# Attention values' first half projected first, by pairs of token tile and slab, and kept in DRAM, with a new table of places for all engines

## Chip, cores and metric

One Trainium2 chip, all eight cores. Core c computes the 128 output rows of its own token tile; its input is the rows up to its own, shifted to the end of 1024, with zero rows in front, so that every core runs the same program over eight token tiles. The metric is device microseconds of the slowest core.

## What is computed

The reference, cut to what matters (x is 1024 x 1024 float32, one layer):

```python
h = rms_norm(x, norm_w)
qa, ka, va, za, qb, kb, vb, zb, ab, bb, gate = jnp.split(h @ w_in, split_points, axis=-1)
ya = diff_attention(qa, ka, va, ...) * silu(za)      # 4 heads, block-causal, two softmaxes
ob = gated_deltanet(qb, kb, vb, ab, bb, ...)         # short conv, decay, chunked delta rule
yb = rms_norm(ob, gdn_norm_w) * silu(zb)
merged = sigmoid(gate[0]) * (ya @ w_up_da) + sigmoid(gate[1]) * (yb @ w_up_gdn)
x = x + merged @ w_out
```

## The kernel before

**Stages.** The rows of x are loaded in eight tiles of 128 tokens (512 KB each), scaled by their inverse root mean square, transposed and multiplied by the norm weights; the result is kept in two parts, `h_hi` (rounded) and `h_lo` (the rest), for 1024 tokens. A weight slab is 128 x 512 (256 KB). It is rounded by ScalarE (`split_hi`) and its rest is taken by GpSimd for the first eight (`split_lo`, `POOL_SPLITS = 8`) and by VectorE for the others. Each projection of a half of the tokens is then 8 slabs x 4 banks x 3 matmuls of 512 columns (hi x hi, hi x lo, lo x hi), 96 matmuls.

**The main stream.** `ORDER` lists the jobs of TensorE; the place of a job is the number of matmuls ahead of it. KB and VB are keys and values of the delta rule by channels, KA and VA those of the attention by tokens, each in two halves of 512 tokens; `ab` the decay inputs, `kprep` the norms of keys, `kT` and `pT` transposes, `qB`, `qA`, `zB`, `zA`, `gate` the core's own tile, `PV`, `yA`, `yB`, `up` and `out` the end. Four PSUM banks form a ring (`BANK_RING`), so a job waits until ScalarE has copied out what was four banks earlier. KB0 stands first; VA0 stands at 648, behind KA1 and kT3.

**The table.** `AT` gives, for each engine and each kind of step, the place in the main stream (times ten) at which it stands. On TensorE a step is put into the stream at that place (`fill_to`); on the other engines the numbers only set the order of the steps, which wait on semaphores for what they need. The steps of the delta rule of eight tiles (`solve`, `update`, `ks` and others) stand in the table.

**The start.** SP loads x tiles 0 to 3, five slabs, x tiles 4 to 7 with three slabs between. Tiles 0 to 3 are scaled by VectorE (`scale_rows`, L1788 and L1790; the second halves of tiles 2 and 3 by ScalarE, L888), all four are transposed by channel block into eight banks (`transpose_x`, L1258), and each bank, 128 channels by 512 tokens, is rounded by ScalarE with the norm weight as the scale (`round_h`, L880) and its rest taken by VectorE (`rest_of_h`, L1796). `first_slabs` (L1302, L1307) begins KB0 in an order that follows the blocks; the other matmuls of jobs by channels are L1340 to L1344, those by tokens L1360 to L1364, those of `ab` L1384. Tiles 4 to 7 are transposed inside the stream (`rest_of_x`, the table's "PE x").

**Attention values.** ScalarE copies VA0's and VA1's banks to `v_tok` (L1168), which lies in the place of `kv` and so waits for the delta rule's tile 3 (`vnew_mm.at(3)`); `PV0` reads it. The first late slabs are loaded over the place of `h` of the first half, so their load waits until VA0 is done.

Of the kernel before, what the change touches and what calls it, by code (L numbers as in the profile page):

```python
# [46 lines left out]
FIRST_SLABS = 3  # L47
# [27 lines left out]
class Job:  # L75
# [3 lines left out]
    def __init__(self, kind, arg, start, units, slabs, banks):  # L79
# [9 lines left out]
ORDER = ["KB0", "ab", "VB0", "kprep0", "KB1", "VB1", "kprep1", "KA0", "zB", "kT0", "kT1", "kT2", "KA1", "kT3", "VA0", "qB", "kT7", "kT5",  # L89
         "kT4", "kT6", "qA", "qprep", "VA1", "kT8", "zA", "gate2", "yB", "pT0", "gate3", "pT1", "PV0", "upB", "PV1",  # L90
# [9 lines left out]
    "POOL lo": [613, 649],  # L100
    "POOL ab": [754],
    "POOL clear": [1321],
    "POOL kp": [2354, 4358, 8816],
    "POOL Vd": [3893, 4507, 5405, 7422],
    "POOL carry": [4141, 4441, 5123, 6085, 6790, 7123],
    "POOL s": [5138, 5358, 5443, 6012, 6717, 7063, 7253, 7375, 8205],
    "POOL late_lo": [8641, 8761, 9240, 9260, 9298, 9404, 9646, 9672, 9729, 9901, 9954, 10009, 10153, 10223, 10243, 10295, 10493, 10545,
        10808, 10896, 11102, 11251, 11307, 11373, 11541, 11620, 11688, 11767],
    "POOL own_lo": [9075],
    "POOL o_pow": [9174],  # L110
    "POOL yb_lo": [9838],
    "POOL a_pow": [10472, 10631, 10995, 11207],
# [4 lines left out]
    "ACT ab_w": [739],  # L117
    "ACT channels": [878, 914, 998, 1106, 2158, 2194, 2247, 2287, 3164, 3213, 3239, 3261, 4125, 4144, 4194, 4235],
    "ACT tap0": [949, 1033, 1141, 1189, 2229, 2268, 2454, 2724, 3275, 3648, 3682, 3708, 4168, 4214, 4315, 4474, 7748, 7770, 7866, 7899],
    "ACT tanh": [1083, 1310, 1683, 1893, 2431, 2579, 2884, 3005, 3839, 3920, 4033, 4138, 4601, 4631, 4948, 4992, 7777, 7958, 7959, 7976],  # L120
    "ACT ab": [1167, 1288],
    "ACT ab_tok": [1319],
    "ACT ab_exp": [1401],
    "ACT k_sq": [1551, 1941, 1986, 2009, 3987, 4068, 4102, 4183],
    "ACT cum": [1629],
    "ACT decays": [1916],
    "ACT kp_rows": [2320, 4294],
    "ACT kp": [2342, 4355, 8107],
    "ACT decay": [2346, 2656, 2814, 3039, 4434, 4607, 4873, 5511],
    "ACT quads": [2703, 2906, 2992, 3128, 4569, 4709, 5564, 5706],  # L130
    "ACT k_tail": [2729, 3602, 4149, 4768, 5137, 5470, 7094],
    "ACT v_in": [3324, 4082, 4340, 4902, 5350, 5741, 7648, 8502],
    "ACT Yc": [3825, 3885, 3993, 4259, 4431, 4802, 5365, 5435, 5452, 7125, 7398, 7637],
    "ACT Xd": [3871, 4464, 5440, 7510],
    "ACT Vc": [3977, 4012, 4654, 4842, 5443, 5651, 7484, 7773],
    "ACT v_new": [4047, 4356, 4971, 5227, 6257, 6867, 7908, 9000],
    "ACT s": [5118, 5134, 5178, 5371, 6378, 6408, 6452, 6489, 8084],
    "ACT s_sq": [5125, 5294, 5376, 5395, 6430, 6484, 6631, 6923, 8133],
    "ACT z": [5446, 9396],
    "ACT kT": [5478, 5500, 5539, 6522, 7787, 7841, 7952, 8043, 9186],  # L140
# [41 lines left out]
    "DVE tap": [981, 1015, 1049, 1078, 1112, 1169, 1224, 1304, 1649, 1687, 1825, 1859, 2250, 2271, 2299, 2321, 2328, 2545, 2679, 2728,  # L182
        2809, 2838, 2892, 2947, 3312, 3742, 3831, 3838, 3869, 3886, 3950, 3986, 4010, 4032, 4066, 4100, 4183, 4197, 4240, 4269, 4325,
# [145 lines left out]
def hybrid_block(nc, x, mask, norm_w, w_in, da_q_gain, da_k_gain, da_lambda, da_out_gain, conv_w,  # L329
                 gdn_a_log, gdn_dt_bias, gdn_norm_w, w_up_da, w_up_gdn, w_out, out):  # L330
    ctx = ExitStack()
    with ctx:
# [326 lines left out]
        def _(sp):  # L659
# [28 lines left out]
            for t in range(4):  # L688
                load_x(t)
# [1598 lines left out]
```

## Time and profile before

| | us |
|---|---|
| three timed runs | 377.5, 379.12, 379.25; median 379.12 |
| profiled execution | 379.14 |
| its span, slowest core (1) | 377.3 |
| cores, shortest to longest | 373.4 to 377.3 |
| TensorE busy | 364.0 |
| VectorE, ScalarE, GpSimd busy | 273.3, 231.5, 105.4 |

Spans run from the first to the last instruction of a core. A matmul's end is modelled, so matmuls overlap in the rows: from one 512-column matmul to the next in the stream it is about 0.23 us, though each row says 0.39.

### The profile page before, as it was taken

Reading aid. Unit: us, or ns where it says so; the run is one execution under the profiler, and the core shown is the slowest. Engines: PE = TensorE matmul, PEld = TensorE weight load, DVE = VectorE, ACT = ScalarE, POOL = GpSimd, SP = SyncE. Lnnn points to the kernel's source line nnn. Section 1 sums busy time; section 2 is a strip of 40 time slices with the busy share of each in tenths; the row PEclk is TensorE's granted clock in tenths of the full one; section 3 lists DMA queues with packets and bytes.
Section 4 is the critical chain, followed back from the end, with each engine's and each line's share of the span. In section 5 each row is a group of like instructions: output and inputs, shape, how many; then the busy total and the mean of one; then the engine's idle time right before and its main releaser. Section 6 shows DMA issues by size and latency. Waiting matters only on the chain.

```text
span 377.3 us, 7455 instructions; the slowest of 8 cores (373.4 to 377.3 us)
## 1 busy us (share of the span) xinstructions
PE 364.0 (96%) x2718; PEld 289.7 (77%) x2718; DVE 273.3 (72%) x691; ACT 231.5 (61%) x527; POOL 105.4 (28%) x91
## 2 busy tenths in 40 slices
PE   5799999999999999999999999999999998999986
PEld 5688668777787778888788888789888665778655
DVE  3585989569999797899867953615745279888785
ACT  2775763756856595766695262248832687996550
POOL 3463000030000215103320302530024355664652
PEclk9899999999999999999999999999999999999999
DMA  7973243522425033324715433338685388676881
GB/s 216 270 210 118 59 83 85 143 62 75 122 76 129 13 70 78 63 76 100 210 30 112 86 79 70 78 50 231 194 216 177 87 251 245 200 221 228 266 230 56
DMA packets 27307, 50.62 MB, mean 134 GB/s; under 512 B 3760, under 2 KB 4232, under 8 KB 27272
## 3 DMA queue, kind: packets, MB, share of 16 engines
q1 hardware_dynamic: 26056, 48.04, 47.6%
q10 hardware_dynamic: 1216, 2.12, 2.4%
q8 instruction: 21, 0.34, 0.4%
q14 instruction: 14, 0.11, 0.2%
HBM read 49.61 MB, written 0.54 MB: 133 GB/s over the span
## 4 chain that ended last, share of the span: by engine, by line
PE 80%; DVE 10%; DMA 4%; ACT 2%; issue 2%; POOL 0%; SPq 0%; DVEq 0%; ACTq 0%
PE PS L1360 8%; PE PS L1364 8%; PE PS L1362 8%; PE PS L1340 5%; PE PS L1344 5%; PE PS L1342 5%; PE PS L1419 4%; PE PS L1409 3%; DMA kv<-in_x 2%; PE PS L1396 2%; PE PS L1384 2%; DMA w_late<-in_w_in 2%; PE PS L1258 2%; PE PS L1621 2%; PE PS L1468 2%
## 5 line engine op out<-in xcount | busy, mean ns | idle before, releaser
L855 ACT ACTIVATE w_hi<-w_raw 128x512 fp32r<-128x512 f32 x61 | 38.0, 628 | 24.4 <-PE PS L1364 19.9
L2005 DVE TENSOR_TENSOR w_lo<-w_raw,w_hi 128x512 fp32r<-128x512 f32 x56 | 38.2, 690 | 15.0 <-ACT w_hi L855 14.9
L758 POOL TENSOR_TENSOR w_late_lo<-w_late,w_late_hi 128x512 fp32r<-128x512 f32 x28 | 39.1, 1407 | 31.7 <-ACT w_late_hi L863 31.6
L1364 PE MATMUL PS<-w_hi,h_lo 128*128 128x512 f32 x112 | 44.6, 398 | 0.0
L1360 PE MATMUL PS<-w_hi,h_hi 128*128 128x512 f32 x112 | 44.6, 398 | 0.0
L1362 PE MATMUL PS<-w_lo,h_hi 128*128 128x512 f32 x112 | 44.3, 395 | 0.0
L832 POOL TENSOR_TENSOR s_r<-s_ss,neg_half 128x8 f32<-128x8 f32 x9 | 17.0, 1884 | 76.1 <-DVE s_ss L1951 76.0
L1868 DVE SCALAR_TENSOR_TENSOR kv<-pre,half_conv,kv 128x512 f32<-128x512 f32 x48 | 35.3, 748 | 2.1 <-ACT kv L959 1.6
L863 ACT ACTIVATE w_late_hi<-w_late 128x512 fp32r<-128x512 f32 x56 | 32.2, 624 | 7.2 <-DMA w_late<-in_w_in 4.4
L2011 DVE TENSOR_TENSOR w_late_lo<-w_late,w_late_hi 128x512 fp32r<-128x512 f32 x28 | 27.2, 996 | 7.6 <-ACT w_late_hi L863 7.6
L1340 PE MATMUL PS<-h_hi,w_hi 128*128 128x512 f32 x68 | 27.4, 403 | 0.4 <-DVE w_lo L2005 0.4
L1344 PE MATMUL PS<-h_hi,w_lo 128*128 128x512 f32 x68 | 27.5, 405 | 0.0
L1342 PE MATMUL PS<-h_lo,w_hi 128*128 128x512 f32 x68 | 27.1, 398 | 0.0
L1360 PEld LDWEIGHTS PS<-w_hi,h_hi 128*128 128x128 f32 x112 | 21.1, 188 | 4.8 <-issue 0.8
L1364 PEld LDWEIGHTS PS<-w_hi,h_lo 128*128 128x128 f32 x112 | 21.1, 188 | 4.1
L1362 PEld LDWEIGHTS PS<-w_lo,h_hi 128*128 128x128 f32 x112 | 21.1, 188 | 4.1
L784 POOL TENSOR_TENSOR V<-VX,quad_of 128x1024 f32<-128x1024 f32 x4 | 8.3, 2086 | 42.2 <-DVE VX L2202 42.2
L1340 PE MATMUL PS<-h_hi,w_early 128*128 128x512 f32 x48 | 19.3, 403 | 0.0
L1342 PE MATMUL PS<-h_lo,w_early 128*128 128x512 f32 x48 | 19.3, 402 | 0.0
L1344 PE MATMUL PS<-h_hi,w_early 128*128 128x512 f32 x48 | 19.0, 395 | 0.0
L1796 DVE SCALAR_TENSOR_TENSOR h_lo<-PS,vec,h_hi 128x512 fp32r<-128x512 f32 x16 | 11.5, 747 | 6.2 <-ACT h_hi L880 6.1
L790 POOL TENSOR_TENSOR Sg<-S,egl 128x512 f32<-128x512 f32 x6 | 7.2, 1202 | 30.4 <-DVE S L2214 20.7
(324 smaller groups left out, 924.5 us busy)
## 6 DMA issues: line engine op xcount, KB each, us to landing
w_raw<-in_w_in SPq DMA_DIRECT2D x92, 256.0 KB, 3.7
w_late<-in_w_in SPq DMA_DIRECT2D x18, 512.0 KB, 5.8
kv<-in_x SPq DMA_DIRECT2D x8, 512.0 KB, 8.6
w_late<-in_w_out SPq DMA_DIRECT2D x8, 512.0 KB, 6.2
grow<-g_dram ACTq DMA_DIRECT2D x8, 256.0 KB, 3.7
w_late<-in_w_up_gdn SPq DMA_DIRECT2D x4, 512.0 KB, 8.2
w_late<-in_w_up_da SPq DMA_DIRECT2D x4, 512.0 KB, 5.4
key_mask<-in_mask SPq DMA_DIRECT2D x1, 512.0 KB, 5.2
```

Of the source, the lines that this page charges most:

```text
L758: pool.tensor_tensor(late_lo(s), place, late_hi(m).bitcast(F32), ALU.subtract).then_inc(late_lo_ready.sem, 1)
L855: act.activation(hi, place, ACT.Copy).then_inc(w_hi_ready.sem, 1)
L863: act.activation(late_hi(m), place, ACT.Copy).then_inc(late_hi_ready.sem, 1)
L1340: pe.matmul(bank, hi[:, cols], h_hi[:, k, toks], start=k == 0, stop=False)
L1342: pe.matmul(bank, hi[:, cols], h_lo[:, k, toks], start=False, stop=False)
L1344: mm = pe.matmul(bank, lo[:, cols], h_hi[:, k, toks], start=False, stop=k == NK - 1)
L1360: pe.matmul(bank, h_hi[:, k, toks], hi, start=k == 0, stop=False)
L1362: pe.matmul(bank, h_hi[:, k, toks], lo, start=False, stop=False)
L1364: mm = pe.matmul(bank, h_lo[:, k, toks], hi, start=False, stop=k == NK - 1)
L1868: dve.scalar_tensor_tensor(out=dst, in0=window(tap), scalar=half_conv[:, channel, tap:tap + 1], in1=dst, op0=ALU.mult, op1=ALU.add).then_i ...
L2005: dve.tensor_tensor(lo, slab_place(s)[0], hi.bitcast(F32), ALU.subtract).then_inc(w_lo_ready.sem, 1)
L2011: dve.tensor_tensor(late_lo(s), slab_place(s)[0], late_hi(m).bitcast(F32), ALU.subtract).then_inc(late_lo_dve_ready.sem, 1)
```

## The change

VA0 moves to the head of `ORDER`, ahead of KB0; behind KA1 the order is now kT3, qB, kT4, qA, kT5, kT6, kT7, qprep, VA1. VA0 is computed by `first_tokens` in pairs of a token tile t and a slab k (`FIRST_PAIRS`), three matmuls each, with h stationary. For this h of the first half is made tile by tile: the norm weights are spread over two PSUM banks by eight transposes (`norm_row`), the scaling of tiles 0 to 3 multiplies by them in the same VectorE instruction, a tile is turned in two groups of four transposes (`turn_tile`), rounded by ScalarE and its rest taken by VectorE (`round_tile`, `rest_of_tile`). Tiles 1 to 3 are turned inside the stream, behind 7, 23 and 32 of its matmuls. Loads of x and slabs alternate. ScalarE no longer scales rows; GpSimd splits slabs 0 to 7 with its powers between them. The four banks of VA0 are copied to the place of `U` (not yet used), stored to `v_dram`, and loaded back to `v_tok` by one DMA on SP's queue after the last early slab and ahead of the late ones. The late slabs' first load waits for KA0. `AT` is new as a whole; the solves of the delta rule, for one, stand at 498, 517, 586, 622, 727, 768, 851 and 897 (before: 404, 419, 488, 522, 625, 686, 790, 890).

```diff
-ORDER = ["KB0", "ab", "VB0", "kprep0", "KB1", "VB1", "kprep1", "KA0", "zB", "kT0", "kT1", "kT2", "KA1", "kT3", "VA0", "qB", "kT7", "kT5",
-         "kT4", "kT6", "qA", "qprep", "VA1", "kT8", "zA", "gate2", "yB", "pT0", "gate3", "pT1", "PV0", "upB", "PV1",
+ORDER = ["VA0", "KB0", "ab", "VB0", "kprep0", "KB1", "VB1", "kprep1", "KA0", "zB", "kT0", "kT1", "kT2", "KA1", "kT3", "qB", "kT4", "qA",
+         "kT5", "kT6", "kT7", "qprep", "VA1", "kT8", "zA", "gate2", "yB", "pT0", "gate3", "pT1", "PV0", "upB", "PV1",
...
-    "PE x": [640, 642, 644, 646, 700, 720, 740, 760],
-    "PE solve": [4040, 4190, 4880, 5220, 6250, 6860, 7900, 8900],
+    "PE x": [1100, 1101, 1102, 1103, 1130, 1200, 1201, 1202],
+    "PE solve": [4980, 5171, 5860, 6220, 7270, 7680, 8510, 8970],
+    "PE turn": [70, 230, 320],
...
+FIRST_PAIRS = [(0, 0), (0, 1), (0, 2), (1, 0), (1, 1), (1, 2), (0, 3), (1, 3), (0, 4), (1, 4), (2, 0), (2, 1), (2, 2), (2, 3), (2, 4),
+               (3, 0), (3, 1), (3, 2), (3, 3), (3, 4), (0, 5), (1, 5), (2, 5), (3, 5),
+               (0, 6), (0, 7), (1, 6), (1, 7), (2, 6), (2, 7), (3, 6), (3, 7)]
...
+            for t, slabs in enumerate([(0,), (1, 2), (3, 4), (5,), (6,), (7,), (), (8,)]):
                 load_x(t)
+                for s in slabs:
+                    load_slab(s)
...
+            sp.wait_ge(v_stored.sem, v_stored.at(3))
+            sp.wait_ge(vnew_mm.sem, vnew_mm.at(3))
+            sp.dma_start(v_tok[:, 0:4, :], v_dram.ap().rearrange("t p n -> p t n")).then_inc(v_back.sem, 16)
...
+            def take_v(t):
+                act.wait_ge(bank_done.sem, bank_done.at(JOBS["VA0"].banks[t]))
+                act.activation(v_first[:, t, :], PS[:, bank_of(JOBS["VA0"].banks[t]), :], ACT.Copy).then_inc(bank_free.sem, 1)
+                act.wait_ge(bank_free.sem, bank_free.at(JOBS["VA0"].banks[t]))
+                act.dma_start(v_dram.ap()[t], v_first[:, t, :]).then_inc(v_stored.sem, 16)
+
+            split_hi(0)
+            square_rows(1)
+            split_hi(1)
+            round_tile(0, 0)
+            round_tile(0, 1)
+            split_hi(2)
+            round_tile(1, 0)
+            split_hi(3)
+            round_tile(1, 1)
+            split_hi(4)
+            square_rows(3)
...
+            def turn_tile(t):
+                if t > 0:
+                    pe.wait_ge(x_scaled.sem, x_scaled.at(t + 1))
+                for m in range(2):
+                    if t == 0:
+                        pe.wait_ge(x_scaled.sem, x_scaled.at(m))
+                    else:
+                        pe.wait_ge(h_lo_ready.sem, h_lo_ready.at(2 * (t - 1) + m))
+                    for j in range(4):
+                        mm = pe.transpose(bank4(4 + m)[:, j, :], x_in[:, t, (4 * m + j) * P:(4 * m + j + 1) * P], ident[:, :])
+                    mm.then_inc(xT_ready.sem, 1)
...
+            def first_tokens(job):
+                for i, (t, k) in enumerate(FIRST_PAIRS):
...
+                    pe.matmul(bank, h_hi[:, k, toks], hi, start=first, stop=False)
+                    yield
+                    if (t, k // 4) not in begun:
+                        pe.wait_ge(h_lo_ready.sem, h_lo_ready.at(2 * t + k // 4))
+                    pe.matmul(bank, h_lo[:, k, toks], hi, start=False, stop=False)
+                    yield
+                    if ("slab", k) not in begun:
+                        pe.wait_ge(w_lo_ready.sem, w_lo_ready.at(n))
+                    mm = pe.matmul(bank, h_hi[:, k, toks], lo, start=False, stop=last)
...
+            square_rows(0)
+            mean_square(0)
+            scale_rows(0)
+            mean_square(1)
+            scale_rows(1)
+            rest_of_tile(0, 0)
+            square_rows(2)
+            mean_square(2)
+            rest_of_tile(0, 1)
+            rest_of_tile(1, 0)
+            scale_rows(2)
+            rest_of_tile(1, 1)
```

## Rows read from the trace of the kernel before

**Rows 1.** The page, part 1: busy us, share of the span, instructions

```profile
PE 364.0 (96%) x2718; PEld 289.7 (77%) x2718; DVE 273.3 (72%) x691; ACT 231.5 (61%) x527; POOL 105.4 (28%) x91
```

**Rows 2.** Waits of TensorE over the span: total, times, longest

```profile
PE PS L1526 <- DMA h_own<-in_norm_w: 3.9, 1, 3.9
PE PS L1258 <- DVE kv L1788: 2.6, 1, 2.6
PE PS L1460 <- DVE prob_c L1995: 1.1, 1, 1.1
...
PE PS L1580 <- DVE U L2130: 0.2, 1, 0.2
```

**Rows 3.** The cores: span and mean granted clock

```profile
core 0: 374.7 us, clock 1.000
core 1: 377.3 us, clock 0.994
```

**Rows 4.** The timeline, TensorE, core 1: start, duration, line

```profile
9.47 1.09 PE L1258 MATMUL PS<-ident,kv 128*128 128x128 f32 x8
...
16.93 0.77 PE L1302 MATMUL PS<-h_hi,w_hi 128*128 128x512 f32 x1
...
43.50 0.39 PE L1384 MATMUL PS<-h_hi,ab_w 128*16 128x512 f32 x1
...
50.91 0.39 PE L1340 MATMUL PS<-h_hi,w_early 128*128 128x512 f32 x1
```

**Rows 5.** The timeline, TensorE, core 0

```profile
48.88 0.39 PE L1384 MATMUL PS<-h_lo,ab_w 128*16 128x512 f32 x1
```

**Rows 6.** Windows of 4 us, five engines' busy us; then granted clock, DMA share, GB/s

```profile
0.00:4.00 4.00, 0.14 (x1) 0.17 (x1) 0.00 (x0) 1.49 (x2) 1.94 (x13) 1.00 0.49 178
4.00:8.00 4.00, 4.00 (x20) 3.94 (x21) 2.44 (x6) 1.15 (x2) 0.55 (x1) 1.00 1.08 231
8.00:12.00 4.00, 2.77 (x23) 2.39 (x22) 1.08 (x3) 1.41 (x3) 0.65 (x2) 1.00 0.92 234
12.00:16.00 4.00, 2.59 (x17) 2.59 (x18) 2.59 (x7) 3.15 (x7) 2.65 (x3) 0.82 1.00 337
16.00:20.00 4.00, 4.00 (x17) 3.46 (x17) 3.12 (x6) 4.00 (x8) 3.10 (x3) 0.75 0.92 196
```

**Rows 7.** The timeline, the first steps on VectorE, GpSimd and ScalarE

```profile
4.94 1.23 DVE L1765 CUSTOM_DVE_ANT_0 sq_junk<-kv 128x1024 f32<-128x1024 f32 x1 [0.64 <-DMA kv<-in_x]
...
6.51 0.55 POOL L762 TENSOR_TENSOR row_r<-row_ms,neg_half 128x1 f32<-128x1 f32 x1 [3.32 <-DVE row_ms L1777]
...
7.10 0.75 DVE L1790 TENSOR_SCALAR kv<-kv,row_r 128x1024 f32<-128x1024 f32 x1 [0.74 <-POOL row_r L762]
...
10.49 1.06 ACT L873 ACTIVATE sq_junk<-kv 128x1024 f32<-128x1024 f32 x1 [2.69 <-DMA kv<-in_x]
```

**Rows 8.** Groups by line, 0 to 40 us: busy, mean ns

```profile
L880 ACT ACTIVATE h_hi<-PS,vec 128x512 fp32r<-128x512 f32 x16 | 10.4, 695 | 4.7 <-PE PS L1258 4.7
...
L1796 DVE SCALAR_TENSOR_TENSOR h_lo<-PS,vec,h_hi 128x512 fp32r<-128x512 f32 x16 | 11.5, 747 | 6.2 <-ACT h_hi L880 6.1
```

**Rows 9.** The timeline at 22.6 us, GpSimd beside VectorE

```profile
22.60 1.29 POOL L752 TENSOR_TENSOR w_early<-w_raw,w_early 128x512 fp32r<-128x512 f32 x1
...
22.67 1.77 DVE L1790 TENSOR_SCALAR kv<-kv,row_r 128x1024 f32<-128x1024 f32 x1
```

**Rows 10.** The timeline, the first late slab rounded (ScalarE) and used (TensorE)

```profile
285.74 1.15 ACT L863 ACTIVATE w_late_hi<-w_late 128x512 fp32r<-128x512 f32 x2 [1.47 <-DMA w_late<-in_w_in]
...
306.04 0.79 PE L1419 MATMUL PS<-w_late_hi,w_hi 128*128 128x512 f32 x1
```

**Rows 11.** Windows 200 to 281 us, and two groups by line

```profile
200.00:281.00 81.00, 81.00 (x658) 69.20 (x658) 46.74 (x143) 39.70 (x89) 16.16 (x10) 1.00 0.52 120
...
L2107 DVE SCALAR_TENSOR_TENSOR r_in<-PS,token_scalars,v_in 128x128 f32<-128x128 f32 x12 | 3.4, 345 | 3.9 <-ACT v_in L1020 3.9
...
L832 POOL TENSOR_TENSOR s_r<-s_ss,neg_half 128x8 f32<-128x8 f32 x9 | 17.0, 1884 | 76.1 <-DVE s_ss L1951 76.0
```

More of the change, by code:

```diff
@@ L1243, in _ @@
                 timed("ACT", "s", range(len(S_TILES))), timed("ACT", "s_sq", range(len(S_TILES))),
[L1244 removed]
+                timed("ACT", "v", [("VA1", t % 4, t) for t in range(4, NT)]), timed("ACT", "kT", KT_ORDER),
                 timed("ACT", "z", ("zB", "zA")), timed("ACT", "gate", GATE_ORDER), timed("ACT", "pT", range(HEADS)),
@@ L1293, in late_slab @@
                 return late_hi(m), late_lo(s)
-            def first_slabs(job, toks):
-                def high(c, k):
-                    pe.wait_ge(w_hi_ready.sem, w_hi_ready.at(SLABS[job.slabs[k]].split))
-                    pe.wait_ge(h_lo_ready.sem, h_lo_ready.at(max(c, k)))
-                    hi, bank = split_place(SLABS[job.slabs[k]].split)[0], bank_for(job.banks[c])
-                    for part in (h_hi, h_lo):
-                        pe.matmul(bank, hi[:, c * P:(c + 1) * P], part[:, k, toks], start=k == 0 and part is h_hi, stop=False)
-                        yield
-                def low(c, k):
-                    lo = split_slab(job.slabs[k])[1]
-                    mm = pe.matmul(PS[:, bank_of(job.banks[c]), :], lo[:, c * P:(c + 1) * P], h_hi[:, k, toks], start=False, stop=False)
-                    if c == HEADS - 1:
+            def first_tokens(job):
+                last_of = {k: max(i for i, pair in enumerate(FIRST_PAIRS) if pair[1] == k) for k in range(NK)}
+                assert sorted(last_of.values()) == list(last_of.values())
+                begun = set()
+                for i, (t, k) in enumerate(FIRST_PAIRS):
+                    n, bank, toks = SLABS[job.slabs[k]].split, PS[:, bank_of(job.banks[t]), :], cols_of(t)
+                    hi, lo, _ = split_place(n)
+                    first, last = ("tile", t) not in begun, k == NK - 1
+                    if ("slab", k) not in begun:
+                        pe.wait_ge(w_hi_ready.sem, w_hi_ready.at(n))
+                    if (t, k // 4) not in begun:
+                        pe.wait_ge(h_hi_ready.sem, h_hi_ready.at(2 * t + k // 4))
+                    pe.matmul(bank, h_hi[:, k, toks], hi, start=first, stop=False)
+                    yield
+                    if (t, k // 4) not in begun:
+                        pe.wait_ge(h_lo_ready.sem, h_lo_ready.at(2 * t + k // 4))
+                    pe.matmul(bank, h_lo[:, k, toks], hi, start=False, stop=False)
+                    yield
+                    if ("slab", k) not in begun:
+                        pe.wait_ge(w_lo_ready.sem, w_lo_ready.at(n))
+                    mm = pe.matmul(bank, h_hi[:, k, toks], lo, start=False, stop=last)
+                    if last:
+                        mm.then_inc(bank_done.sem, 1)
+                    elif i == last_of[k]:
@@ L1309, in low @@
                         mm.then_inc(w_used.sem, 1)
+                    begun |= {("tile", t), ("slab", k), (t, k // 4)}
                     yield
-                for step in range(HEADS):
-                    for k in range(min(step, FIRST_SLABS)):
-                        yield from high(step, k)
-                    if step < FIRST_SLABS:
-                        for c in range(step + 1):
-                            yield from high(c, step)
-                    for k in range(min(step, FIRST_SLABS)):
-                        for c in range(HEADS):
-                            if max(c, k + 1) == step:
-                                yield from low(c, k)
@@ L1827, in _ @@
             scale_rows(7)
-            for n in range(NK, 2 * NK):
-                rest_of_h(n)
+            split_lo(8)
+            split_lo(9)
+            split_lo(10)
+            split_lo(11)
+            for k in range(4):
+                rest_of_h(k)
+            split_lo(12)
+            rest_of_h(4)
+            rest_of_h(5)
+            split_lo(13)
+            rest_of_h(6)
+            rest_of_h(7)
             dve.wait_ge(lam_loaded.sem, 16)
```

468 lines of the change are left out of this document (217 added, 251 removed), and 48 rows, old and new, of the table AT.

## The prediction

> **What bounds the kernel now.** I read the page's busy shares first, then TensorE's waits, then the cores, then the first 50 us instruction by instruction. The page gives TensorE 96% of the span, VectorE 72% and ScalarE 61% [rows 1]. In the list of its waits the reader is to see how little there is to win behind the opening: 3.9 us for the norm weights and 2.6 us for the scaled rows of x lie before the first real matmul; of the seven lines below them the first has 1.1 us, in the tail, and the last 0.2, and they come to 3.3 us [rows 2]. So the time is the moment at which the real matmuls begin, plus a stream of them (0.23 us from one 512-column matmul to the next) that hardly stops. The cores view says the same: core 1 is the last, 2.6 us behind core 0 [rows 3], and most of that is already there at the start. On core 1 the first real matmul stands at 16.93 us, the first of `ab` at 43.50 and the first of VB0 at 50.91 [rows 4]; on core 0 the last of `ab` stands at 48.88 [rows 5], on core 1 one matmul ahead of 50.91, at 50.68: 1.8 us of those 2.6. On core 1 the granted clock was 0.82 of full between 12 and 16 us, after TensorE had stood idle for 2.6 us [rows 2, 6].
>
> **The start, part by part.** After the change 96 matmuls of VA0 run ahead of KB0, pair by pair, and 24 transposes of tiles 1 to 3 run among them. I work out when VA0 ends.
> Loads: the core had moved 0.71 MB by 4 us, 1.64 by 8, 2.57 by 12 and 3.92 by 16 (the GB/s times 4 us, summed, [rows 6]). A tile of x is 0.52 MB, a slab 0.26. In the new order x0 is through at 0.52 MB, w0 0.79, x1 1.31, w1 1.57, w2 1.84, x2 2.36, w4 2.88, x3 3.41. Today x2 (1.57 MB, moved by 7.7 us) was first used at 10.49, a lag of 2.8 us, and x0 at 4.94 [rows 7]; I take 1.9 us for x1 (moved by 6.6, lands at 8.5), 2.5 for w1 (10.2), 2 for x3 (16.5).
> VectorE, tile 0: squares 1.3, mean 0.15, GpSimd's power ends at 7.06 [rows 7]. The scaling becomes an operation with a PSUM operand, in two halves; the nearest row has 0.747 for such a half [rows 8], so 7.9 and 8.6, and two groups of four transposes (0.13 each: 8 in 1.09, [rows 4]) end at 8.4 and 9.1.
> ScalarE: ahead of the first rounding its order has the squares of tile 1 (1.06 [rows 7] and 0.19 for reading the sum, from 8.5, so 9.8) and the rounding of w1 (from 10.2, 10.9). So the first rounded half tile is there at 10.9 + 0.7 = 11.6 [rows 8], and with it the first real matmul, 5.3 us ahead of today's.
> VectorE, tile 1: mean at 9.9, power 10.8, scaling of 1024 elements 1.4 (twice 0.7; today 0.75, [rows 7]) until 12.2, and only then the low part of tile 0, 0.75, at 13.0: the second matmul waits for it. So the 5.3 us shrink to about 4.
> From 13.0: 95 matmuls at 0.23 = 21.9; 24 transposes at 0.13 = 3.1; tile 1 is turned at 14.3 but its low part comes behind the squares of tile 2 (1.3) and tile 0's other half, at 16.3, where TensorE has done only tile 0's first three pairs (15.2): 1.1 of waiting. VA0 ends at 39.1. Tiles 2 and 3 then arrive ahead of their use (scaled at 17.7 and 21.1, used from 19.4 and 22.5). Slabs 5 to 7 wait for their ring place until pair (3, 0) and then go through GpSimd at 1.3 each, with powers of 0.55 between [rows 7, 9]; they are just in time.
> Behind it KB0 takes 22.1 and, as today, 4.5 for its 32 transposes and waits (43.50 - 16.93 - 22.1), and `ab` 7.4 [rows 4]: VB0 begins at 39.1 + 34.0 = 73.1. Today VB0 begins at 50.91, and VA0's 22.1 comes later: 73.0. **The start is worth +0.1 us** on core 1. Where did 5.3 us go? 1.4 and 1.1 into waits for VectorE, 3.1 into transposes that today lie ahead of the first matmul. Bounds: if VectorE kept up from the first pair, 11.6 + 22.1 + 3.1 = 36.8, 2.3 us better; if the clock is low until about 18 us, some 2 us worse (rival C).
>
> One rule bears on the new scaling. Today a scaling of 1024 elements took 0.75 us alone [rows 7] and 1.77 us where a GpSimd split had begun 0.07 us before it [rows 9].
> The Trainium skill's page "SBUF — State Buffer" (the rules on the shared port pair) says that VectorE and GpSimd lock each other out of that pair for a whole instruction when VectorE runs in a two-port mode, and that an operation with one SBUF operand outside those modes doesn't contend; the trace agrees for the first half. By that rule the new scalings of tiles 0 to 3, whose other operand lies in PSUM, would stay at 1.4, and those of tiles 4 to 7 would still be held up.
> None of this is in the sum, since tiles 4 to 7 have until matmul 110 of the stream.
>
> **What moves at no cost.** ScalarE's four copies of VA0's banks were there before (0.6 each); now they stand behind the end of VA0, where KB0's first matmuls need three banks at once: the last is free about 0.8 us after VA0's end, its first use is 9 matmuls (2.1 us) in. The four stores (1.05 MB) leave on ScalarE's queue at 35 to 40 us, when the opening's loads are through and KB0's slabs 8 to 12 are in their ring; if they met a slab that is waited for, they would hold it up by at most their own 4 us (1.05 MB at about 250 GB/s, from [rows 6]). The load back (1.05 MB) stands on SP's queue ahead of the late slabs, whose first are rounded at 285.74 today and used at 306.04 [rows 10]: it makes them 4 us later, inside 20 us of slack. Its waits (the stores, v_new of tile 3) are over by 180 us. The new GpSimd order has its powers between splits, counted above.
>
> **The middle.** Up to kT3 the same jobs and the same delta-rule steps follow each other as today, 96 matmuls later: the solves of tiles 0 to 4 stand at 498, 517, 586, 622 and 727, against 404, 419, 488, 522 and 625. Behind KA1 the 22.1 us of VA0 are gone, and tiles 5 to 7 close up (768, 851, 897; today 686, 790, 890). In that stretch, 200 to 281 us, VectorE was busy 46.7 us and ScalarE 39.7 of 81 [rows 11]. In 59 us the same work is 79% and 67%. It fits, but with little room where steps are in a row: the solve of tile 5 stands 6 matmuls (1.4 us) behind tile 4's state product, and between them VectorE has four operations of 0.345 [rows 11], so it is late by some 0.5 us; and VA1's four banks wait for ScalarE, whose order now has kT5 to kT7, the q squares and two weight roundings in a row (each 0.6), another 0.5. KA1's first key tile has 34 matmuls (7.8 us) for bank copies, squares, a sum, a power on GpSimd of 1.9 [rows 11] and a scaling: without the power seven steps of 0.6 to 0.8, some 5 us, so 6.9, and no wait. I take **+1.0 us**. Bounds: 0, and +5 (rival B).
>
> **The tail** keeps its order of jobs. Its waits come to 2.0 us, the longest 1.1 [rows 2]; a new table can move them by 1 either way: 0.
>
> **The sum**, against the profiled execution's own 379.14 (span 377.3, 1.8 outside it; the median of the three timed runs is 379.12, so no correction): 379.1 + 0.1 + 1.0 + 0 = **380.2 us**. What a measurement of this kernel can tell from no change is about 0.5%, 1.9 us; so this is a forecast of no measurable change.
>
> **Rivals.**
> A, the start pays. VectorE keeps up (loads land 1 us earlier than I took, or the waits for low parts overlap the transposes), VA0 ends at 36.8, and no wait is added later: 379.1 - 2.3 = 376.8. And the slowest core may gain more: today core 1 is last mostly because it began late, and a start that hangs on one tile of x, not four, may spread less; then 375.5. For it: TensorE's wait for the rows of the first four tiles is 2.6 us, and none later is half as long [rows 2]. Against: the order of VectorE's work puts tile 1's scaling ahead of tile 0's low part. Chance 0.23.
> B, the cover between KA1 and VA1 is gone. VectorE's idle time in 200 to 281 us is 34.3 us, and 22.1 of it goes. It decides from the point at which more than 12.2 us of it was forced by the order (waits for bank copies, state products, GpSimd's powers). If half was, 17.2 - 12.2 = 5.0 us late, TensorE standing at tile 5's and 6's solves and at the kT jobs: 384.2. For it: every step of the chain crosses from TensorE to another engine and back. Against: the solves of tiles 0 and 1 stand 15 matmuls apart today without a wait, and 5 to 7 are 46 and more apart. Chance 0.20.
> C, the clock. After the change TensorE idles from 9.2 to 11.6 us and again for tile 1. Core 1 lost 1.8 us against core 0 with its clock at 0.82 and then 0.75 up to 20 us [rows 4 to 6], and core 0's mean clock was 1.000 [rows 3]. If the last core runs its first pairs at the low level, it loses about 2 more: 382.2. Against: the waits hide part of it.
> The Trainium skill's page "TensorE: Matmul & The Clock Gate" (the two states) gives 1.2 GHz for an idle array and 2.4 for a busy one; the trace's drop to half agrees, and by that rule more idle time at the start speaks for C.
> Chance 0.15.
> The forecast: 0.42.
>
> **How the numbers follow.** Faster by over 0.5% is A and a little of the forecast's own spread: 0.24. Slower by over 0.5% (above 381.0) is B, C and the upper edge of the forecast: 0.38. Within 0.5%: 0.38. The likeliest case's own range is 378 to 382. The range that should hold 8 in 10 takes in most of A and C and the price of B: 376.0 to 385.0.
>
> **What would show each step.** The first matmul of VA0 near 11.6 us and its second near 13.0; the last near 39; VB0's first near 73; a granted clock below 1 before 18 us on more cores than two (C). In the waits of TensorE between 200 and 281 us: under 1.5 us in all (forecast), near 5 (B). Wrong would be a first matmul before 10 us or after 14, VA0 ending outside 36.5 to 41.5, or new waits in the tail above 2 us.

## The result, and the profile after

The changed kernel takes **383.57 us** (median of four runs, 381.82 to 387.79) where the kernel before takes 379.19 (377.5 to 379.62). Compared by fast runs alone (387.79 is a slow one: the cores of one die, or of both, at a lower granted clock and some per cent longer), the ratio is 1.0095, with a 95% interval of 1.0059 to 1.0131. The kernel is slower, by about twice what I had said a measurement can tell from no change. The forecast was 380.2 us, "no measurable change" its likeliest case; the time lies inside the range of 376.0 to 385.0, in the part that belonged to rival C.

The profiled execution took 381.82 us, with a span of 379.3 on the slowest core, core 4, and 2.5 outside it. The first part of its page and the cores (span, mean granted clock) answer to [rows 1, 3]:

```profile
PE 365.7 (96%) x2710; PEld 290.3 (77%) x2710; DVE 279.9 (74%) x691; ACT 229.2 (60%) x523; POOL 103.6 (27%) x91
```

```profile
core 0: 379.0 us, clock 0.991
core 1: 376.5 us, clock 0.995
...
core 4: 379.3 us, clock 1.000
```

TensorE is as busy as before, and the last core is another one: core 1, last before at 377.3, is now 0.8 us shorter, and cores 0, 2, 4 and 6 are the long ones. So the cores have to be read one by one. I took five moments from the timeline of each core: the first real matmul, the last of `ab`, the last of kprep1, the first of the scores and the last of the output (the start of each). Their means over eight cores, in us:

| | first real | `ab` ends | kprep1 ends | scores | end |
|---|---|---|---|---|---|
| before | 15.8 | 49.3 | 139.2 | 300.8 | 371.8 |
| before, VA0's 22.1 us moved to the front | 15.8 | 71.4 | 161.3 | 300.8 | 371.8 |
| after | 11.6 | 74.7 | 162.8 | 303.3 | 374.2 |

Against the second row the changed kernel loses 3.3 us up to the end of `ab`, gets 1.8 back by kprep1, loses 1.0 between kprep1 and the scores, and 0.1 less is spent behind them: 2.4 us in all, and on the slowest core 2.0 (379.3 against 377.3); the other 0.7 us of the profiled executions' 2.7 lie outside the span. (In both the 1.8 and the 1.0 there are 1.3 us of work that changed its side of kprep1, as shown further down.) **The loss is made in the first 42 us.** This is TensorE there on core 4 (start, duration, line; in brackets the wait ahead), which answers to [rows 4]:

```profile
8.28 1.97 PE L1283 MATMUL PS<-ident,kv 128*128 128x128 f32 x8 [0.91 <-DVE kv L1798]
...
12.07 0.77 PE L1332 MATMUL PS<-w_hi,h_hi 128*128 128x512 f32 x1 [1.39 <-ACT h_hi L885]
13.71 0.79 PE L1336 MATMUL PS<-w_hi,h_lo 128*128 128x512 f32 x1 [0.88 <-DVE h_lo L1808]
14.31 0.63 PE L1340 MATMUL PS<-w_lo,h_hi 128*128 128x512 f32 x1
14.73 0.63 PE L1332 MATMUL PS<-w_hi,h_hi 128*128 128x512 f32 x1
...
16.44 1.91 PE L1283 MATMUL PS<-ident,kv 128*128 128x128 f32 x8
...
19.00 0.42 PE L1332 MATMUL PS<-w_hi,h_hi 128*128 128x512 f32 x1
19.26 0.40 PE L1336 MATMUL PS<-w_hi,h_lo 128*128 128x512 f32 x1
...
22.27 1.03 PE L1283 MATMUL PS<-ident,kv 128*128 128x128 f32 x8
...
37.69 0.50 PE L1340 MATMUL PS<-w_lo,h_hi 128*128 128x512 f32 x1 [1.10 <-POOL w_lo L759]
...
42.17 0.40 PE L1360 MATMUL PS<-h_hi,w_early 128*128 128x512 f32 x1
```

The reader is to see the steps between starts: 0.42 to 0.43 us from one matmul to the next at 14.3, 0.23 to 0.26 from 19.0 on; and eight transposes in 1.91 us at 16.44, 1.03 at 22.27. From 13.7 on, 5.3 us of real work go at half pace. On core 4 that is no fall: tile 0's transposes at 8.28 took 1.97 us already, and it had not yet worked at the full pace at all. The other seven cores were faster there (1.27 to 1.74 us for the same eight) and slow again at the second matmul, behind the pause of 1.7 to 2.7 us for the first rounded half tile. Core 0:

```profile
8.10 1.32 PE L1283 MATMUL PS<-ident,kv 128*128 128x128 f32 x8 [0.71 <-DVE kv L1798]
...
11.56 0.77 PE L1332 MATMUL PS<-w_hi,h_hi 128*128 128x512 f32 x1 [1.92 <-ACT h_hi L885]
```

On core 2 the windows say so outright (busy us of five engines, then granted clock, DMA share, GB/s; [rows 6] of before had 0.82 and 0.75 on core 1):

```profile
8.00:12.00 4.00, 2.07 (x10) 1.54 (x10) 1.23 (x4) 2.83 (x6) 2.06 (x3) 0.64 1.01 323
12.00:16.00 4.00, 3.02 (x6) 2.10 (x7) 3.97 (x6) 0.96 (x2) 2.63 (x3) 0.50 1.03 354
16.00:20.00 4.00, 4.00 (x16) 3.41 (x15) 2.00 (x4) 2.44 (x5) 1.46 (x2) 0.58 1.01 257
20.00:24.00 4.00, 4.00 (x24) 3.35 (x23) 2.42 (x5) 1.67 (x4) 1.81 (x3) 1.00 0.95 327
```

0.50 is the lower of the two levels, 1.2 GHz against 2.4. In the profile before, the mean granted clock of 8 to 20 us was below 1 on two cores of eight (0.86); after, on seven (0.57 to 0.86), and on the eighth, core 4, the column says 1.00 while the steps above say half.

TensorE's waits on core 4 (us in total, times, longest), which answer to [rows 2]:

```profile
PE PS L1555 <- POOL tri L748: 2.6, 1, 2.6
PE PS L1360 <- ACT pre L968: 1.7, 2, 1.0
PE PS L1332 <- ACT h_hi L885: 1.4, 1, 1.4
PE PS L1340 <- POOL w_lo L759: 1.1, 1, 1.1
...
PE PS L1336 <- DVE h_lo L1808: 0.9, 1, 0.9
```

Two are new and lie behind the start: 1.1 us for slab 7's low part at 37 us, and 1.7 us (0.4 on the odd cores) for ScalarE's copies of KB1's banks at 127 to 130 us.

### The profile page after: what moved, and what is told of

The parts are those of the page before. It is cut to its first block, busy times and chain, and to the rows that moved or that the text cites. A ratio compares the mean times of both kernels' runs of the same rounds, so it can differ in the third digit from the quotient of the medians.

```text
span 379.3 us, 7418 instructions; the slowest of 8 cores (376.4 to 379.3 us)
## 1 busy us (share of the span) xinstructions
PE 365.7 (96%) x2710; PEld 290.3 (77%) x2710; DVE 279.9 (74%) x691; ACT 229.2 (60%) x523; POOL 103.6 (27%) x91
## 4 chain that ended last, share of the span: by engine, by line
PE 86%; DVE 4%; DMA 4%; POOL 2%; issue 1%; ACT 1%; SPq 0%; DVEq 0%; ACTq 0%
PE PS L1360 6%; PE PS L1362 6%; PE PS L1364 6%; PE PS L1380 6%; PE PS L1382 6%; PE PS L1441 6%; PE PS L1384 6%; PE PS L1431 3%; DMA kv<-in_x 2%; PE PS L1728 2%; PE PS L1638 2%; PE PS L1406 2%; PE PS L1418 2%; PE PS L1492 2%; PE PS L1340 2%; PE PS L1447 2%
## 5 line engine op out<-in xcount | busy, mean ns | idle before, releaser
L1380 PE MATMUL PS<-w_hi,h_hi 128*128 128x512 f32 x88 | 35.7, 406 | 0.0
L1384 PE MATMUL PS<-w_hi,h_lo 128*128 128x512 f32 x88 | 35.0, 397 | 0.0
L1382 PE MATMUL PS<-w_lo,h_hi 128*128 128x512 f32 x88 | 34.8, 396 | 0.0
L1360 PE MATMUL PS<-h_hi,w_early 128*128 128x512 f32 x56 | 23.1, 412 | 0.0
L1364 PE MATMUL PS<-h_hi,w_early 128*128 128x512 f32 x56 | 22.4, 400 | 0.0
L1362 PE MATMUL PS<-h_lo,w_early 128*128 128x512 f32 x56 | 22.3, 398 | 0.0
L1384 PEld LDWEIGHTS PS<-w_hi,h_lo 128*128 128x128 f32 x88 | 16.6, 188 | 3.3
L1382 PEld LDWEIGHTS PS<-w_lo,h_hi 128*128 128x128 f32 x88 | 16.6, 188 | 3.0
L1380 PEld LDWEIGHTS PS<-w_hi,h_hi 128*128 128x128 f32 x88 | 16.6, 188 | 3.0
L865 ACT ACTIVATE w_early<-w_raw 128x512 fp32r<-128x512 f32 x22 | 13.6, 627 | 7.7 <-PE PS L1364 5.7
L1360 PEld LDWEIGHTS PS<-h_hi,w_hi 128*128 128x128 f32 x72 | 13.5, 188 | 5.2 <-ACT pre L968 1.4
```

The costliest lines, as they stand in the source:

```text
L865: act.activation(hi, place, ACT.Copy).then_inc(w_hi_ready.sem, 1)
L1360: pe.matmul(bank, hi[:, cols], h_hi[:, k, toks], start=k == 0, stop=False)
L1362: pe.matmul(bank, hi[:, cols], h_lo[:, k, toks], start=False, stop=False)
L1364: mm = pe.matmul(bank, lo[:, cols], h_hi[:, k, toks], start=False, stop=k == NK - 1)
L1380: pe.matmul(bank, h_hi[:, k, toks], hi, start=k == 0, stop=False)
L1382: pe.matmul(bank, h_hi[:, k, toks], lo, start=False, stop=False)
```

## The experiments

Where one chip carries the comparison, its own time of the kernel before is given. The means over cores are read as in the table above, from one profiled execution of each kernel. Where kernels are alike up to `ab` these means agree within 0.1 us (74.7, 74.7 and 74.8 in the changed kernel, g_nostore and d_nofill; 73.6 twice in a_fill and a2_fill), though they come from several chips.

**a_fill and a2_fill: more spare matmuls at the start.** In the PE block, and in `first_tokens` behind the first matmul:

```
-            keep_streaming(4)
+            keep_streaming(6)
             turn_tile(0)
-            keep_streaming(1)
+            keep_streaming(7)
...
+                    if i == 0:
+                        keep_streaming(2)
```

> The changed kernel with more spare matmuls on TensorE at the start: six instead of four ahead of the transposes of tile 0, seven instead of one behind them, two more between the first and the second real matmul. Nothing else moves. Clock theory (the stop-and-go work from 8 to 16 us leaves TensorE at 1.2 GHz, so that some nine 512-column matmuls go 0.43 us apart and the eight transposes of tile 1 take 1.9 us instead of 1.0): the real matmuls behind 13.7 us go 0.23 us apart on most cores, the last matmul of ab comes some 2.5 us earlier than in the changed kernel (mean of eight cores there 74.6 us, so near 72), and the time falls from 383.6 to about 381. Rival (the clock is low but the data paces the start; waits for VectorE and ScalarE take the place of slow matmuls): ab ends within 0.7 us of 74.6, new waits for h_lo, w_hi or kv between 14 and 20 us, time within 1 us of 383.6.

On this chip the first four cores ran at a mean clock of 0.96 to 0.99 with every kernel, the one before included, so none of its times is used: only the first 75 us are. `ab` ends at 73.6 instead of 74.7. Core 4, where every step from 11 us on is now the fast one:

```profile
7.88 1.31 PE L1283 MATMUL PS<-ident,kv 128*128 128x128 f32 x8 [0.62 <-DVE kv L1800]
9.03 1.73 PE L1554 MATMUL PS<-ident 128*128 128x128 f32 x14
11.31 0.47 PE L1332 MATMUL PS<-w_hi,h_hi 128*128 128x512 f32 x1 [0.55 <-ACT h_hi L885]
11.62 0.60 PE L1554 MATMUL PS<-ident 128*128 128x128 f32 x4
12.96 0.50 PE L1338 MATMUL PS<-w_hi,h_lo 128*128 128x512 f32 x1 [0.73 <-DVE h_lo L1810]
13.30 0.39 PE L1342 MATMUL PS<-w_lo,h_hi 128*128 128x512 f32 x1
13.53 0.40 PE L1332 MATMUL PS<-w_hi,h_hi 128*128 128x512 f32 x1
...
16.01 0.66 PE L1283 MATMUL PS<-ident,kv 128*128 128x128 f32 x4 [0.95 <-DVE h_lo L1810]
```

The half pace is gone here and on five other cores, and it had hidden something: TensorE reaches tile 1's second group of transposes early and waits 0.95 us for the low part of tile 0. That is why 1.1 us comes of it and not 2.5. On cores 3 and 5 the steps of 0.43 us came back behind the second matmul, in spite of the spare ones; VA0 ended there at 41.2 and 40.9, and at 39.95 to 40.2 on the four cores with the full pace and a first matmul at about the same time (11.3 to 11.7). So within one execution the half pace is worth 0.7 to 1.2 us net. Both theories hold a part.

> The kernel of a_fill again, the changed kernel with more spare matmuls at the start and nothing else, because the chip of that run held its first four cores at a mean clock of 0.965 to 0.985 in every kernel, so that its time says little. There the mean over eight cores of the end of ab was 73.6 us against 74.7 in the changed kernel (74.7 also without the stores). If this is the half pace, ab ends at 73.6 again and the time is 0.5 to 1.2 us below 383.5; if it was the chip, ab ends near 74.6 and the time is 383.5.

`ab` ends at 73.6: the same again, again with the low clock left on two cores (0 and 6). The time is 384.53 us against 384.6 before on that chip, a ratio of 1.002 (0.9992 to 1.0048), where the changed kernel had 1.0095 on another. The end of `ab` accounts for 1.1 us, 0.3%; that the ratio fell by more may be the chip, which held the kernel before back too. The expected absolute times can't be compared for the same reason.

**d_nofill: no spare matmul at all** (all three calls of `keep_streaming` taken out).

> The changed kernel without any spare matmul at the start. Clock theory: TensorE is still at 1.2 GHz when the real matmuls begin, on all eight cores, and stays there about as long as on the slowest core of the changed kernel (to 19 us) or longer; ab ends 0.5 to 1.5 us later (mean 75.1 to 76.1), time 384 to 385. Rival (spare matmuls don't matter, only the data does): ab ends within 0.3 us of 74.6 and the first real matmul is a little earlier, time 383.6 or less.

`ab` ends at 74.8, 0.1 later than with them. The clock theory's 0.5 to 1.5 us did not come: the changed kernel's few spare matmuls bought next to nothing, in all likelihood since the pause behind tile 0's transposes (1.4 us and more without work) remained with them.

**b_pool: GpSimd's order.**

```
             split_lo(5)
-            row_pow(5)
             split_lo(6)
-            row_pow(6)
             split_lo(7)
+            row_pow(5)
+            row_pow(6)
             row_pow(7)
```

> The changed kernel with GpSimd's list in another order: the low parts of slabs 5, 6 and 7 one behind the other, and the powers of tiles 5, 6 and 7 behind them instead of between them. In the changed kernel TensorE waits 1.1 us at 36 us for slab 7's low part. Theory that this wait is on the path: it goes, ab ends 1.1 us earlier (mean near 73.5), time about 382.5, as tiles 5 to 7 have until 45 us to be scaled. Rival (tiles 5 to 7 become late instead): the wait comes back as one for kv at the transposes of the second half near 45 us, ab ends within 0.3 us of 74.6.

`ab` ends at 73.1, 1.6 us earlier, and no wait for `kv` at 45 us took its place. 1.1 of it is the wait, which is gone on all eight cores. The rest isn't the edit's: on core 4 the half pace lasted 4.8 us behind the second matmul in this execution, 5.3 in the changed kernel's. The rows of GpSimd in the changed kernel (core 4) show what stood between slab 5's low part at 30.75 and slab 7's at 36.38, two powers and two waits for them:

```profile
30.75 1.30 POOL L759 TENSOR_TENSOR w_lo<-w_raw,w_hi 128x512 fp32r<-128x512 f32 x1 [1.03 <-ACT w_hi L865]
33.35 0.55 POOL L769 TENSOR_TENSOR row_r<-row_ms,neg_half 128x1 f32<-128x1 f32 x1 [1.30 <-DVE row_ms L1790]
33.87 1.30 POOL L759 TENSOR_TENSOR w_lo<-w_raw,w_hi 128x512 fp32r<-128x512 f32 x1
35.86 0.55 POOL L769 TENSOR_TENSOR row_r<-row_ms,neg_half 128x1 f32<-128x1 f32 x1 [0.69 <-DVE row_ms L1790]
36.38 1.26 POOL L759 TENSOR_TENSOR w_lo<-w_raw,w_hi 128x512 fp32r<-128x512 f32 x1
```

**e_order: VectorE's and ScalarE's order in the opening.** VectorE's part:

```
             scale_rows(0)
+            square_rows(1)
             mean_square(1)
-            scale_rows(1)
             rest_of_tile(0, 0)
-            square_rows(2)
-            mean_square(2)
+            scale_rows(1)
             rest_of_tile(0, 1)
+            mean_square(2)
```

> The changed kernel with the opening's order of VectorE and ScalarE changed: ScalarE rounds both halves of tile 0 ahead of any squares and of slab 1's rounding; VectorE takes the squares of tile 1 (ScalarE those of tile 2) and forms the low part of tile 0's first half ahead of the scaling of tile 1. My prediction's step says that 1.4 us is lost at the second matmul and 1.1 at tile 1, for VectorE's order. If so the first real matmul comes near 10 us (11.6 mean in the changed kernel), the second near 11.9 (13.7 on the slowest core), and ab ends 1 to 2 us earlier, time about 382. Rival (clock theory above): TensorE only starts its slow phase earlier; what is gained at the first matmul is lost in more matmuls at 0.43 us or in waits for slab 1, and ab ends within 0.5 us of 74.6.

The first real matmul comes at 9.3, 2.3 us earlier; `ab` ends at 72.8, 1.9 earlier. On core 4 the second matmul stands at 10.67, earlier than the 11.9 expected, and then the next thing is missing: slab 2 (0.80 us, at 13.27), and behind that pause the steps are long again:

```profile
8.61 0.47 PE L1332 MATMUL PS<-w_hi,h_hi 128*128 128x512 f32 x1
10.67 0.51 PE L1336 MATMUL PS<-w_hi,h_lo 128*128 128x512 f32 x1 [1.59 <-DVE h_lo L1808]
...
13.27 0.77 PE L1332 MATMUL PS<-w_hi,h_hi 128*128 128x512 f32 x1 [0.80 <-ACT w_hi L865]
13.83 1.91 PE L1283 MATMUL PS<-ident,kv 128*128 128x128 f32 x8
```

**h_start: all of these together**, with `rest_of_tile(0, 0)` moved on, ahead of `square_rows(1)`, and `rest_of_tile(0, 1)` ahead of `scale_rows(1)`, and 6, 2 and 1 spare matmuls.

> Everything found for the opening at once: GpSimd's three low parts in a row, VectorE's low part of tile 0's first half ahead of the squares of tile 1 (which it takes over from ScalarE), its second half ahead of the scaling of tile 1, ScalarE's roundings of tile 0 ahead of all squares, and more spare matmuls (six ahead of tile 0's transposes, two behind, one between the first two real matmuls). Theory that the start is lost to three separate things (TensorE at half pace, VectorE's order, slab 7's low part): their gains add, ab ends near 70.5 us (mean of eight cores; 74.6 in the changed kernel), the last matmul of VA0 near 37.5. But what is won is partly given back behind KB1: the chain of the decay rows' load (grow), VectorE's gam, ScalarE's gam stands ahead of the copies of KB1's banks on ScalarE, and the wait of TensorE there (0.4 to 1.7 us in the changed kernel) grows to 2 us or more; time 380 to 381.5 where the changed kernel takes 383.6. Rival (that wait doesn't grow with an earlier start, it was the chip's doing in the last runs): time near 379.5.

`ab` ends at 71.3 (0.8 later than expected, 3.4 earlier than in the changed kernel, and level with the 71.4 of before): the gains don't add to 4.6, as they share pauses; a low clock still shows on five cores between 12 and 18 us. The time is **379.84 us against 379.25** before on this chip, a ratio of 1.0017 (0.9993 to 1.004): no different from before. So an opening with no change to the idea repairs nearly all of it; how much each of the three parts gives inside it wasn't taken apart. The wait behind KB1 did grow, from a mean of 0.9 us over the cores to 1.3, with 2.2 on core 4; ScalarE there:

```profile
122.58 0.63 ACT L1011 ACTIVATE gam<-gam 128x512 f32<-128x512 f32 x1 [2.10 <-DVE gam L2128]
...
124.40 0.58 ACT L968 ACTIVATE pre<-PS 128x512 f32<-128x512 f32 x1
124.99 1.27 ACT L1086 ACTIVATE u_quad<-U 32x128 f32<-32x128 f32 x4
...
126.40 0.58 ACT L968 ACTIVATE pre<-PS 128x512 f32<-128x512 f32 x1
```

ScalarE stands for 2.1 us at `gam`, which waits for VectorE, which waits for the load of the decay rows (1.68 us; issue to landing 3.1 to 6.7 us on this core, 3.1 to 4.1 on core 0, which waits 0.4 us). The bank copies are queued behind it, and the four quads stand between the first copy and the second. Behind these waits the granted clock of core 4 was 0.72 over 126 to 132 us as well. The rival for that wait falls, though the time came out close to its 379.5.

**g_nostore: no stores of VA0's rows, no load back**.

> The changed kernel without the four stores of VA0's rows to DRAM and without the load back (2.1 MB of traffic less; the PV job then reads stale rows). My prediction's step: they cost nothing, as they leave when the opening's loads are through and come back inside 20 us of slack. Then ab ends within 0.3 us of 74.6, the time from the scores' first matmul to the end stays at 70.9 us, and the time at 383.6. Rival (the stores disturb the slab loads at 38 to 45 us, or the load back makes the late slabs late): ab ends 0.5 us or more earlier, or the stretch behind the scores gets shorter by 0.5 us or more.

`ab` ends at 74.7, scores to end takes 70.9, the time is 383.44 us (ratio 1.011, 1.0064 to 1.0157, against 379.25). PV0 then reads stale rows and the result is false; the other steps are as they were. The round trip through DRAM costs nothing that these two numbers show. It is also the changed kernel's loss measured once more, on h_start's chip.

**i_quads and j_dlo: places in the middle.**

```
-    "ACT quads": [3570, 3880, 4000, 4160, ...
+    "ACT quads": [3570, 3880, 4000, 4255, ...
```

> The same as the run before it in this list, and on ScalarE the four copies of U's quads of tile 3 behind all four copies of KB1's banks instead of behind the first. Theory (ScalarE's order decides how long TensorE waits behind KB1 for its banks): the second and the later of the waits for the bank copies go, 1 to 1.3 us; the first, behind the decays, stays; time 1 us less than the run before. Rival (the solve of tile 3 becomes late by as much, and TensorE waits there, near 145 us): no gain.

> The same as the run before it, and on VectorE two low parts of slabs (places 3790 and 3820) ahead of the operation that waits for the decay rows of tile 2. Theory: the wait of TensorE for w_lo or w_early near 112 us (0.5 to 0.8 us on six of the last run's cores) goes, time 0.5 us less. Rival: the wait comes from the slabs' loads, not from VectorE's order, and stays.

380.74 us (1.0032, 1.0003 to 1.0061) and 379.99 (1.002, 1.0001 to 1.004): nothing won. In i_quads the wait behind KB1 fell from a mean of 1.3 us to 0.6, and one of 0.9 to 1.3 us for VectorE's low parts appeared near 137 us, presumably as VectorE begins the column steps of the solve later; in j_dlo the wait near 112 us went, as expected of the place, and that one stayed (core 4):

```profile
PE PS L1362 <- DVE w_lo L1824: 1.3, 2, 1.1
```

**k_best, l_nospare, m_pool1: those low parts one step earlier too.**

```
-    "DVE lo": [..., 4450, 4660, ...
+    "DVE lo": [..., 4350, 4555, ...
```

> The opening of h_start with five more spare matmuls ahead of slab 1's low part, where TensorE stood idle for 1.5 to 2.0 us and fell to half pace behind it on the cores that show it; in the middle the two moves of j_dlo, and two more low parts of VectorE (places 4450 and 4660, for which TensorE waited 0.2 and 1.0 us) one step earlier between the column steps. Theory (what is left of the loss is TensorE's half pace at 12 to 17 us and places in two engines' lists): ab ends near 70.3 us (mean of eight cores; 71.3 in h_start), the waits for w_lo behind 130 us go, time 377.5 to 378.5, so below the kernel before (379.2). Rival (the slowest core is set by when the decay rows' load lands, not by places): waits of 1 us and more for bank copies or slabs come back elsewhere between 110 and 140 us, time 379.5 or more.

> The run before it in this list with no more spare matmuls than the changed kernel has (four ahead of tile 0's transposes, one behind). Clock theory: TensorE drops to half pace again at the pause for slab 1's low part, ab ends 0.8 to 1.5 us later than in k_best (near 71.5), time 1 us more. Rival (with VectorE's new order the pause is over before the half pace costs anything): same as k_best within 0.3 us.

> The k_best kernel with GpSimd's low part of slab 1 ahead of the power of tile 1 (and two spare matmuls there, not five). The pause at the third matmul of pair (0, 1) gets some 0.5 us shorter, but tile 1 is scaled 0.7 us later. If TensorE's supply is limited by slab 1 alone, ab ends 0.5 us earlier than in k_best; if it is limited by tile 1 and slab 2 (the next data), ab ends at the same time or up to 0.5 us later.

All three fail: 393.1 us (ratio 1.0222, 1.0177 to 1.0267), 389.07 (1.0123) and 389.77 (1.0162), against 384.6 before on this chip. The low parts are in time now, and the solve is not: TensorE waits once for `VX`, which VectorE makes at the end of the solve's column steps, 1.8 us on all cores of the latter two and on six of k_best. k_best, core 0, VectorE's timeline and then TensorE's:

```profile
142.06 0.42 DVE L2217 TENSOR_TENSOR VX<-v_diag,even_odd 128x256 f32<-128x256 f32 x1
142.52 0.45 DVE L2225 STREAM_TRANSPOSE VX<-VX 128x256 f32<-128x256 f32 x1
```

```profile
143.02 0.72 PE L1670 MATMUL PS<-VX,U 32*32 32x16 f32 x64 [1.81 <-DVE VX L2225]
...
147.96 0.63 PE L1368 MATMUL PS<-h_hi,w_lo 128*128 128x512 f32 x1
148.39 0.63 PE L1364 MATMUL PS<-h_hi,w_hi 128*128 128x512 f32 x1
```

```profile
144.00:146.00 2.00, 2.00 (x69) 1.32 (x67) 1.97 (x5) 0.47 (x2) 0.00 (x0) 0.81 0.53 136
146.00:160.00 14.00, 14.00 (x129) 10.53 (x128) 9.88 (x17) 7.47 (x15) 1.89 (x1) 0.50 0.09 20
```

The granted clock of core 0 is 0.81 in 144 to 146 us, 0.50 from 146 to 160, and 0.71 in 160 to 164; kprep1 ends at 169.7 there. Core 2 has the same wait of 1.8 us and keeps 1.00 from 20 to 280 us; its kprep1 ends at 160.7, though its `ab` ended only 1.1 us earlier. From the end of `ab` to that of kprep1 core 2 takes 88.3 us, the five cores with the low clock 92.7 to 98.8. l_nospare shows the same: the wait of 1.8 us on all eight cores, a low clock from 143 us on for 11 to 18 us on five of them, which take 93.5 to 96.9 us, and 88.2 to 88.8 on the three others. **So a pause of 1.8 us was followed by 4 to 10 us of loss on five cores of eight, in either kernel.** In a2_fill, on k_best's chip, and in h_start, i_quads and j_dlo, none of which waits over 1.1 us there, no core has a low clock between 132 and 280 us. That the pause is the cause rests on this; e_order speaks for caution, as three of its cores fell to half pace at about 150 us behind pauses of 1.2 us and less. What spares the other cores isn't shown. All this is slower than either theory had it.

What k_best was to tell about the five more spare matmuls is lost in this. Its `ab` ended at 73.2, later than in h_start, but 0.7 us of that is there at the first real matmul already (10.1 against 9.4), where the two kernels are alike. A low clock at 13 to 19 us shows on six of its cores, on seven in l_nospare, on five in h_start: five more spare matmuls did not end it. l_nospare, with the few of the changed kernel, ends `ab` at 71.8, 1.4 us before k_best, where the clock theory had it 0.8 to 1.5 behind and the rival level: neither held. m_pool1, at 72.2, lies between; it differs from k_best in two things at once.

## Where the prediction held and where it failed, by its own steps

- *Loads and the first real matmul at 11.6.* Measured 11.6 on the mean, 11.0 to 12.1. Right. So is the reading that VectorE's order would hold up the second one: 13.2 on the mean (12.7 to 13.75), predicted 13.0.
- *From 13.0: 95 matmuls at 0.23, 24 transposes at 0.13, and 1.1 of waiting; VA0 ends at 39.1.* **This is the step that failed.** VA0 ended (KB0 began) at 42.17 on core 4, past the edge at which I had said the forecast would be wrong (41.5), and at 40.6 on core 1. The price of 0.23 holds from 19.0 us on. Between 13.71 and 19.00 there are eight matmuls and eight transposes, 2.8 to 2.9 us at the fast steps; they took 5.3. The terms: +0.7 the second matmul, +2.4 half pace, +1.1 slab 7, -1.1 for tile 1's wait, which the slow stretch swallowed: 3.1 of 3.1. Of these the prediction had the half pace only as its rival C, and slab 7's wait not at all.
- *Slabs 5 to 7 "just in time".* Missed: 1.1 us late. I had named the powers between them and the 1.3 each, and not added them up against pairs of 0.7 us. b_pool won 1.6 us with it.
- *KB0 and `ab`: 34.0 us from VA0's end to VB0.* 33.4 on core 4 (42.17 to 75.53). VB0 began at 73.98 on core 1, where I had forecast 73.1, and at 75.53 on core 4. I priced core 1 because it had been the last; the half pace lasted longest elsewhere. A forecast for the slowest of eight has to ask which core becomes the slowest.
- *Stores, load back: nothing.* Right, g_nostore. *Tail: 0.* Right: 71.0 before, 70.9 after.
- *The middle: +1.0.* The number came out, 1.0 between kprep1 and the scores, but by luck: the late steps that I had added up to it aren't there. No wait of 0.2 us or more shows on core 4 in 200 to 281 us (B would have needed 5), though VectorE was busy 60.5 us of 81 and ScalarE 52.3, against 46.7 and 39.7 [rows 11]. The 1.0 is work that changed its side of kprep1: eight matmuls of tile 1's solve (about 0.9 us) and four transposes of tile 2's values (about 0.4) stood ahead of kprep1's last matmul before and stand behind it now. Core 0, before (138.94) and after (163.44):

```profile
136.81 1.05 PE L1621 MATMUL PS<-r_in,V 128*128 128x128 f32 x8
137.70 0.60 PE L1609 MATMUL PS<-ident,kv 128*128 128x128 f32 x4
```

```profile
164.62 1.16 PE L1638 MATMUL PS<-r_in,V 128*128 128x128 f32 x8
...
169.27 0.60 PE L1626 MATMUL PS<-ident,kv 128*128 128x128 f32 x4
```

These 1.3 us are in the 1.8 gained ahead of kprep1 too. Without them the two stretches are 0.5 and 0.3 us shorter than before, in spite of the wait behind KB1 (0.4 to 1.7), which the kernel before hasn't. So the term should have been a little below nothing; where the 0.8 comes from stays open, but for some 0.4 of idle time less behind kprep1.
- *Rival C* had the mechanism and nearly the price (about 2 us, 382.2; the profiled execution took 381.82). That the total agrees so well is in part luck: slab 7's wait, the middle's 1.0 and the 0.7 outside the span aren't C's. Its sign, a clock below 1 at the start on more than two cores, came on seven. Its chance of 0.15 was too small, for a reason that stood in my own text: I counted 3.5 us of idle time at the start, had seen core 1 lose 1.8 us behind a pause of 2.6, and took it for a matter of the last core only. After the change the opening is matmul, pause, matmul, pause, on every core.
The Trainium skill's page "TensorE: Matmul & The Clock Gate" (the two states) says that an idle array falls to 1.2 GHz; the trace agrees, with 0.50 and steps of 0.43 us, and by that rule C deserved more than 0.15.
- *Rival A*, the start pays: false as built. h_start shows how far a repaired opening gets: even with before, not ahead.
- The median (383.57) is 1.8 us above the profiled execution, and the slowest span in the two runs next to it is 381.5 and 381.8. No profile covers these; that the half pace is longer in some runs than in others fits, and isn't shown.

## What to carry to other kernels

Work that is brought forward into a stretch in which data arrives piece by piece runs at the pace of a stop-and-go TensorE: price it from rows of a stop-and-go stretch (0.43 us a matmul here), not from the stream (0.23), and ask it of every core. In an engine's in-order list, add up what stands between two parts that the bottleneck uses one behind the other; here two small powers, and the waits for what they need, cost 1.1 us. And moving a place in a tight list to clear a wait of 1 us can put a longer one at the next step of the chain: look at what is queued behind it before it is moved.

## What the runs showed of the hardware

- A pause of 1.8 us of TensorE in mid-kernel was followed by some 15 us at 0.50 of the clock on one core and by none on another with the same pause (k_best, cores 0 and 2). I had thought of it as something of the start. Nor does the length of the pause decide: in the kernel before, core 4 went on at the full pace behind 1.5 us at 97 us, and at half pace for some 4 us behind 0.6 us at 187 us.
- The granted clock's column can miss it: core 4 of the changed kernel shows 1.00 from 0 to 20 us, with matmuls 0.43 us apart. The steps between starts are the surer sign.
- VectorE's squares of a tile took 1.23 us alone and 1.83 us when begun beside a low part of GpSimd (core 4, at 5.32 and 13.58 us). The scaling with one operand in PSUM took 1.28 us beside GpSimd's low parts (at 11.78) and 1.40 in two halves, nearly alone (at 7.48); the one without it 0.75 alone and 1.78 beside a low part (at 29.75 and 33.94). That is how the prediction had it.
- The same load of 256 KB (`grow`) landed in 3.1 to 4.1 us on one core and in up to 6.7 on another of the same execution (h_start, cores 0 and 4).
